# Sampled attention of a hybrid decoder step: seven places for selected pages, first pages asked for ahead, block choice by two sorts of eight

### What does this kernel compute?

```python
s_c = jnp.einsum('bqghd,bngd->bqghn', qg, kc) * scale          # kc, vc: 32 block sums of 64 cached rows each
p_c = masked_softmax(s_c, vis[None, :, None, None, :], (-1,))
o_c = jnp.einsum('bqghn,bngd->bqghd', p_c.astype(vc.dtype), vc)
imp = jnp.where(cand, jnp.sum(p_c, axis=3), -1.0)              # importance of each of the 32 blocks
_, top = lax.top_k(imp, min(N_SEL - 1, nb))                    # the 15 largest, and the current block
...                                                            # softmax over the chosen blocks' rows
o = g[..., 0:1] * o_c + g[..., 1:2] * o_s + g[..., 2:3] * o_w  # + a window of 512 rows
```

### What was edited?

Nothing changes in what is computed. (1) SyncE gets a program in the `prompt_attention` block: it asks there for summed pages c0, c1 and all four selected quarters and the window of request 0, while SyncE had nothing to do there before. Two of the summed places move into `xT`, whose content is kept in DRAM by then. (2) Selected quarters have seven places instead of four, used in rotation: quarter q of request b is number 4b + q and goes into place (4b + q) mod 7. So in turn b only quarter 3 of b + 1 is asked for after `pv0`; quarters 0 to 2 of b + 2 are asked for after `pvw`. (3) The order on SyncE becomes: page numbers of b + 2 ahead of the waits; after `summed`, c0; after `pv0`, the fourth quarter and c1; after `pvw`, window, new rows, c2, c3 and three selected quarters. (4) The loops are written out eight times on all engines. (5) The choice of blocks: eight largest (`max`), these replaced by -1e30 (`match_replace`), eight largest of the rest, the last of them overwritten (`memset`) so that seven remain, these replaced; every replaced block is chosen. It takes the place of five instructions over 128x1024 elements.

```diff
+    sel_slot = pages[0:4] + [pages[5], more[0], page_rows(qT_rows)]
+    slot = dict(w=pages[4], c0=page_rows(xT_rows[:, 0:2048]), c1=page_rows(xT_rows[:, 2048:4096]), c2=more[1], c3=more[2])
+    def page_numbers(first, n):
+        numbers = table[0:1, first:first + n].bitcast(I32)
+        return nc.values_load_multi_w_load_instructions(numbers, engines=[mybir.EngineType.SP], min_val=0, max_val=a["cache_kv_cmp"].shape[1] - 1)[1]
+    def load_summed(sp, q, four):
+        for j in range(4):
+            sp.dma_start(slot[f"c{q}"][:, j:j + 1, :], cmp_[ds(four[j], 1), :, :].rearrange("n t c -> t n c")).then_inc(landed[f"c{q}"], 16)
+    def load_selected(sp, i, four):
+        for j in range(4):
+            sp.dma_start(sel_slot[i % 7][:, j:j + 1, :], sel_[ds(four[j], 1), :, :].rearrange("n t c -> t n c")).then_inc(sel_landed[i % 7], 16)
...
@@ prompt_attention
+            @block.sync
+            def _(sp):
+                numbers = page_numbers(0, 8)
+                for q in range(2):
+                    load_summed(sp, q, numbers[4 * q:4 * q + 4])
+                for half in range(2):
+                    numbers = page_numbers(8 * half, 8)
+                    for q in range(2):
+                        load_selected(sp, 2 * half + q, numbers[4 * q:4 * q + 4])
+                load_window(sp, 0)
...
@@ sample_attention, SyncE
+                numbers = page_numbers(8, 8)
+                for q in (2, 3):
+                    load_summed(sp, q, numbers[4 * q - 8:4 * q - 4])
+                numbers = page_numbers(NPG, 12)
+                for i in (4, 5, 6):
+                    load_selected(sp, i, numbers[4 * i - 16:4 * i - 12])
+                new_rows(0)
+                numbers = page_numbers(NPG, 16)
+                sp.wait_ge(summed, 1)
+                settled(sp)
+                for q in Q:
+                    load_summed(sp, q, numbers[4 * q:4 * q + 4])
+                for b in range(LAST):
+                    after = b + 2 < DB
+                    if after:
+                        numbers = page_numbers((b + 2) * NPG, 16)
+                    fourth = page_numbers((b + 1) * NPG + 12, 4)
+                    if after:
+                        sp.wait_ge(summed, b + 2)
+                        settled(sp)
+                        load_summed(sp, 0, numbers[0:4])
+                    sp.wait_ge(PE.sem, PE.at("pv0", b))
                     settled(sp)
+                    load_selected(sp, 4 * b + 7, fourth)
+                    if after:
+                        load_summed(sp, 1, numbers[4:8])
                     sp.wait_ge(PE.sem, PE.at("pvw", b))
                     settled(sp)
+                    load_window(sp, b + 1)
+                    new_rows(b + 1)
+                    if after:
+                        for q in (2, 3):
+                            load_summed(sp, q, numbers[4 * q:4 * q + 4])
+                        numbers = page_numbers((b + 2) * NPG, 12)
+                        for q in range(3):
+                            load_selected(sp, 4 * b + 8 + q, numbers[4 * q:4 * q + 4])
...
@@ sample_attention, VectorE
-                    own(tt(gt, other, each, ALU.is_gt))
-                    own(tt(eq, other, each, ALU.is_equal))
-                    own(tt(eq, eq, const("earlier", NBLK, NBLK), ALU.mult))
-                    own(tt(gt, gt, eq, ALU.add))
-                    own(nc.vector.tensor_reduce(rank, gt, AX.X, ALU.add))
-                    DV.done("bias", nc.vector.tensor_scalar(bias, rank, NSEL - 1.5, NEG, ALU.is_gt, ALU.mult))
+                    own(nc.vector.max(top[:, 0, :], imp))
+                    own(nc.vector.match_replace(rest, top[:, 0, :], imp, GONE))
+                    own(nc.vector.max(top[:, 1, :], rest))
+                    own(nc.vector.memset(top[:, 1, NSEL - 9:8], GONE))
+                    own(nc.vector.match_replace(imp, top[:, 1, :], rest, GONE))
+                    DV.done("bias", nc.vector.tensor_scalar(bias, imp, 0.5 * GONE, NEG, ALU.is_gt, ALU.mult))
...
-                with pe.Fori(0, LAST) as b:
-                    turn(b, False)
-                turn(LAST, True)
+                for b in range(DB):
+                    turn(b, b == LAST)
```

More of the change, by code:

```diff
@@ L1001, in arrived, with rows_of @@
         def arrived(eng, name, b):
-            eng.wait_ge(landed[name], b * 64 + 64)
+            if name[0] == "s":
+                i = 4 * b + int(name[1])
+                eng.wait_ge(sel_landed[i % 7], i // 7 * 64 + 64)
+            else:
+                eng.wait_ge(landed[name], b * 64 + 64)
+        def rows_of(name, b):
+            return sel_slot[(4 * b + int(name[1])) % 7] if name[0] == "s" else slot[name]
         LAST = DB - 1
@@ L1009, in _ @@
             def _(sp):
[L1010 to L1030, removed]
-                    settled(sp)
[L1032 to L1046, removed]
+                def new_rows(b):
+                    sp.dma_start(vnew[0:TS, 0:1, :], o["kv_sel_sample"][0, b:b + 1, :, 1].rearrange("b t g d -> t b (g d)")).then_inc(v_in, 16)
+                    sp.dma_start(vnew[0:TS, 1:2, :], o["kv_win_sample"][0, b:b + 1, WIN - TS:WIN, 1].rearrange("b t g d -> t b (g d)")).then_inc(v_in, 16)
@@ L1160, in pv @@
                             for g in range(NKV):
-                                last = mm(bank[6][group(g), 0:HD], keys[:, group(g)], slot[f"s{q}"][:, j, head_cols(g)], start=q == 0 and j == 0, stop=False)
+                                last = mm(bank[6][group(g), 0:HD], keys[:, group(g)], rows_of(f"s{q}", b)[:, j, head_cols(g)], start=q == 0 and j == 0, stop=False)
                         PE.done(f"pv{q}", last)
@@ L1218, in turn @@
                     act.wait_ge(PE.sem, PE.before(b))
-                    AC.done("q", nc.scalar.copy(qb.unsqueeze(1), qrows[:, ds(b, 1), :, :]))
+                    AC.done("q", nc.scalar.copy(qb.unsqueeze(1), qrows[:, b:b + 1, :, :]))
                     def keys(n):
@@ L1257, in turn @@
                         src = bank[0][0:HD, 128:256].rearrange("p (j e q) -> p j e q", e=2, q=TS)[:, :, e, :]
-                        AC.done(f"out{e}", nc.scalar.copy(oT[64 * e:64 * e + 64, :, ds(b * TS + T, TS)], src))
+                        AC.done(f"out{e}", nc.scalar.copy(oT[64 * e:64 * e + 64, :, b * TS + T:b * TS + T + TS], src))
                     AC.turn()
                 take_sums(0)
-                with act.Fori(0, LAST) as b:
-                    turn(b, False)
-                turn(LAST, True)
+                for b in range(DB):
+                    turn(b, b == LAST)
             @block.vector
@@ L1316, in turn @@
                     DV.turn()
-                with dve.Fori(0, LAST) as b:
-                    own.body(b, OWN2)
+                for b in range(DB):
                     turn(b)
-                own.end(LAST)
-                turn(LAST)
-    OWN2 = 17
     sample_attention()
```

39 lines of the change are left out of this document (18 added, 21 removed).

### What does the profiler show before the change?

How to read it: one execution, slowest core, us unless ns; L and a number is a source line. 1 busy time by engine, 2 the same in 40 slices (tenths; PEclk the granted TensorE clock), 3 DMA queues, 4 the chain that set the end, 5 groups by cost and what they waited for, 6 DMA issues and landing times. The chain is left out here.

```text
span 2918.2 us, 61299 instructions
## 1 busy us (share of the span) xinstructions
PE 2554.3 (88%) x23034; PEld 2264.0 (78%) x23034; DVE 1476.4 (51%) x2685; ACT 1013.3 (35%) x1985; POOL 491.6 (17%) x649
## 2 busy tenths in 40 slices
PE   6897875766789879999999798989999899999899
PEld 4895662333479857777777698979999899999898
DVE  4553432534435346666665454356666433666632
ACT  3333322323333333333333333234444332444332
POOL 0000006554200034444434100000000000000000
PEclk9996556767789979999999899989999999999999
DMA  4840006575465223233323564334444444444443
GB/s 167 269 120 11 0 28 226 197 234 192 162 200 151 74 57 76 71 75 76 76 73 76 176 197 134 120 108 147 150 147 146 131 150 139 147 151 146 127 156 109
DMA packets 369858, 378.70 MB, mean 130 GB/s; under 512 B 37626, under 2 KB 329549, under 8 KB 368409
## 3 DMA queue, kind: packets, MB, share of 16 engines
q1 hardware_dynamic: 363956, 358.77, 40.3%
q0 software_dynamic: 1296, 13.11, 1.2%
q10 hardware_dynamic: 4438, 4.40, 0.6%
HBM read 356.53 MB, written 27.94 MB: 132 GB/s over the span
## 5 line engine op out<-in xcount | busy, mean ns | idle before, releaser
L228 DVE TENSOR_TENSOR ffn_lo<-ffn_raw,ffn_hi 128x1024 fp32r<-128x1024 f32 x264 | 319.5, 1223 | 366.9 <-ACT ffn_hi L224 366.7
L224 ACT CAST ffn_hi<-ffn_raw 128x1024 fp32r<-128x1024 f32 x264 | 275.6, 1048 | 558.1 <-PE banks L340 522.1
L340 PE MATMUL banks<-n_hi,ffn_hi 128*128 128x320 f32 x1408 | 437.9, 311 | 15.8 <-DVE ffn_lo L228 15.8
L340 PE MATMUL banks<-n_lo_ffn,ffn_hi 128*128 128x320 f32 x1408 | 436.8, 310 | 0.0
L340 PE MATMUL banks<-n_hi,ffn_lo 128*128 128x320 f32 x1408 | 436.6, 310 | 0.0
L340 PEld LDWEIGHTS banks<-n_hi,ffn_hi 128*128 128x128 f32 x1408 | 265.9, 189 | 17.2 <-issue 17.0
L340 PEld LDWEIGHTS banks<-n_lo_ffn,ffn_hi 128*128 128x128 f32 x1408 | 265.9, 189 | 0.0
L340 PEld LDWEIGHTS banks<-n_hi,ffn_lo 128*128 128x128 f32 x1408 | 265.8, 189 | 0.0
L340 PE MATMUL banks<-g_hi,ffn_hi 128*128 128x320 f32 x704 | 219.9, 312 | 13.5 <-DVE ffn_lo L228 13.5
L2117 POOL TENSOR_TENSOR gate_low<-work,gate_high 128x512 fp32r<-128x512 f32 x128 | 167.7, 1311 | 339.2 <-ACT gate_high L1998 339.1
L340 PE MATMUL banks<-g_lo,ffn_hi 128*128 128x320 f32 x704 | 218.9, 311 | 0.0
(11 more groups left out here) (437 smaller groups left out, 5768.9 us busy)
## 6 DMA issues: line engine op xcount, KB each, us to landing
ffn_raw<-w_up SPq DMA_DIRECT2D x176, 512.0 KB, 3.5
ffn_raw<-w_down SPq DMA_DIRECT2D x88, 512.0 KB, 3.3
ring_attention<-cache_kv_sel SPq DMA_DIRECT2D x128, 256.0 KB, 3.6
work<-w_in SPq DMA_DIRECT2D x128, 256.0 KB, 2.8
work<-cache_kv_cmp SPq DMA_DIRECT2D x96, 256.0 KB, 3.6
shift_raw<-w_in SPq DMA_DIRECT2D x48, 512.0 KB, 3.6
qkv_raw<-w_in SPq DMA_DIRECT2D x40, 512.0 KB, 4.6
merge_raw<-w_out SPq DMA_DIRECT2D x32, 512.0 KB, 3.4
```

What stands on the lines that cost most here:

```text
L224: self.nc.scalar.copy(self.hi[:, j % 4, :, 0:n], self.raw[:, j % 4, :, 0:n]).then_inc(self.rounded, 1)
L228: self.nc.vector.tensor_tensor(self.lo[:, j % 4, :, 0:n], self.raw[:, j % 4, :, 0:n], self.hi[:, j % 4, :, 0:n].bitcast(F32), ALU.subtract ...
L340: ins = nc.tensor.matmul(out, lhs, rhs, start=first and n == 0, stop=last and n == 2)
```

### How fast was the old version?

| | us |
|---|---|
| median of 3 runs | 2923.83 (2919.3 to 2931.64) |
| the profiled execution's own time | 2920.01 |
| its span in the trace | 2918.2 |
| `sample_attention` in it | 427 to 811 |

### What did the forecast say?

Waits, not a full engine, bound the sampled attention: TensorE waited for selected pages, later for the ranking. Gains 9.2 + 75.4 + 7.8 = 92.4 us off 2920.01 gave 2827.6, as a median 2831; range 2811 to 2864.

### Faster or slower?

Change in run time: -3.6%.

The changed kernel takes 2820.81 us (median of four runs, 2813.26 to 2824.34) against 2925.39 us of the kernel before (2919.3 to 2931.64): a ratio of 0.9643 with a 95% interval of 0.9629 to 0.9657, some 104.6 us less. The forecast was 2831, its range 2811 to 2864.

The account below looks back on a forecast made before the run.

Parts of the forecast that it names:

- The first S: Start of `tp0` in turn 0 of the sampled attention: forecast at 480.0 instead of 489.2, a gain of 9.2 us.
- The steady turn: Sampled attention, one `tp0` start to the next: 33 us instead of 45.56, six turns gaining 75.4 us.
- (b): SyncE's loop in a steady turn: page issues, page numbers, loads and three waits, 31 to 34 us.
- (a): TensorE's loop in a steady turn, no longer waiting for pages, with a higher clock: 28 to 33 us.
- (c): DMA loop in a steady turn: 36 pages, 9.44 MB, 30.4 us at 310 GB/s to 33.0 at 286.
- (d): Summed-page loop in a steady turn: c0 issued 0.3 us after its start, then POOL and block sums, 30 to 32 us.
- rival (1): Steady turn: the queue has gaps or SyncE is late; 36 to 42 us a turn, 2849 to 2885 us; chance 0.14.
- three marks of being wrong: TensorE waiting for POOL over 5 us a turn, SyncE never waiting for `summed`, VectorE's small instructions over 1 us.
- The last turn: Last turn of the sampled attention, to the end of `fin`: 39.5 us instead of 47.3, a gain of 7.8 us.
- (2): Rival: all transfers go at the best rate; turn of 29.5 to 31 us, 2810 to 2819 us; chance 0.09.
- (3): Rival: POOL locks VectorE out, small instructions waiting 4.2 us each; turn some 42.5 us, 2888 us; chance 0.05.
- (4): Rival: slower through written-out code, instruction blocks stopping TensorE; turn of 51 us, 2939 us; chance 0.03.

Follow-up runs that it names:

- e3: Changed kernel with the first pages asked for at the start of the sampled attention, not during the prompt attention: 2839.44 us.
- e9: Changed kernel with page numbers read once and GpSimd multiplying two of four pages of each group from request 2 on: 2799.39 us.
- e11: Changed kernel with page numbers read once and half the columns of selected and window pages loaded after the first filling: 2798.82 us.
- e8: Changed kernel with GpSimd multiplying only two of the four pages of each group from request 2 on: 2819.29 us.
- e10: Changed kernel loading only 256 of 512 columns of selected and window pages, on all 128 partitions, after the first filling: 2821.35 us.
- e5: Changed kernel with SyncE reading each page number once, 16 instead of 32 a turn: 2806.85 us.
- e6: Changed kernel with SyncE reading 12 more page numbers a turn, not used: 2842.13 us.
- e1: Kernel before with only the loops of the sampled attention written out, on all engines: 2928.36 us, ratio 1.0017.
- e7: Changed kernel loading only the first 64 of 128 rows of selected and window pages after the first filling: 2836.11 us.

### Why was the prediction right, and where it was off?

**The first S** was right in its two larger terms and at 480.14 against 480.0. GpSimd began at 430.90, 3.96 us earlier (forecast 3.9, a choice of the middle between 0 and 7.7, so that it came so near is luck), and at 458.53 for request 1 instead of 466.94, another 4.45 earlier (forecast 4.7). The third term, 0.6 for undisturbed multiplications, is also there (9.89 for eight against 5.59 for four), though the text had put part of it into the second term already. The 28 early DMAs cost nothing, as forecast. The 9.2 us were right as the gain of the first S on the kernel before. As the worth of the early part in the new order they are too small: e3 lost 22 us of S0, near the 25 that the text named for the case without cover.

**The ranking** took 1.95 us of VectorE in turn 3, and 2.69 at most, for the 2.6 forecast. The nearest row was the right one to choose: `max` 0.20, `match_replace` 0.27 with the loading of its eight values, `memset` 0.06. `bias` still has 0.18 to 1.31 us.

**The steady turn**: 32.03 for 33. The four loops were the right ones, and (b), the one with the highest bounds, sets the turn, but they lay less close together than written: the other three are 2.2 to 3.7 us below it. By loop:

- (a) TensorE 28 to 33: 28.6 by e9 and e11, in which no wait for pages or GpSimd above 0.3 us is left. The page waits and the ranking fell out as forecast, and the clock rose from 0.74 to 0.89.
- (b) SyncE 31 to 34: 32.1 of its own, in the changed kernel and in e8. The price of a load was open between 0.3 and 1.2 us: it goes by its count only in part, about 0.95 for 12 or 16 numbers and 0.30 for four. The changed kernel shows no wait for the sums after S0, which by the forecast's own mark means that (b) bounds.
- (c) DMA 30.4 to 33: too high. 336 GB/s in the row of 580 to 606 us and 332 over six turns of e9 are above the 310 that was taken as the best rate; 9.44 MB at 332 are 28.4 us. By e10 this loop doesn't bound. The Trainium skill ("DMA: Bandwidth & Descriptors", Bandwidth) puts a core's HBM limit near 358 GB/s, its share while both cores of a pair stream, an estimated 26.4 us a turn. The queue went from 310 toward it and, over a turn or more, did not reach it.
- (d) c0, GpSimd, sums, 30 to 32: from the issue of c0 to the next S 29.6 in the mean, 29.9 with the 0.3 in front. The step that failed here is "c0 issued at S + 0.3": only turn 0 had it. Because SyncE came to its wait 1.2 to 3.9 us after S, (d) was lengthened by that, to 33.3 in turn 3.

So the turn was the largest of the four loops, (b), handed on through (d): TensorE waited 18.6 us for GpSimd, which waited for pages, which waited for page numbers to be put into registers. "What is late next is no single thing" did not hold, for less work on SyncE shortened the turn (e5) and more lengthened it (e6), while fewer multiplications (e8) or bytes (e10) left SyncE's round at 32.0 to 32.3. The text had seen the cause, in rival (1) ("takes up c0 only after page numbers"), gave it T of 36 to 42, and left it out of the forecast's own loop (d). The choice of 33, "none runs without gaps", was 1.0 too long: SyncE ran nearly without them.

Of the forecast's three marks of being wrong, two came: SyncE shows no wait for `summed`, and single small instructions of VectorE take over 1 us. The first tells of the mechanism above; the second cost little. The third did not: TensorE waits 3.1 us a turn for GpSimd, under the 5.

**The last turn**: 9.4 for 7.8; the clock and the ranking gave somewhat more.

**"The loops written out cost nothing"** was off by a little: 4.7 us by e1, and T 0.5 longer. That is in the old order, in which SyncE had 11 us and more of waiting in every turn; what it costs in the new one, where SyncE has none, no run tells (an estimate stands in the last section). "What follows the stage hangs on its end alone" held in kind; the stretch itself moved by 7 us between the two profiled executions. From the sum's 7.2 us too little and these 7.1 us comes nearly all of the 14.4 us by which the profiled execution, 2813.26, lies under the 2827.6 forecast for it. The median, 2820.81, lies 10.2 under its 2831.

**The rivals.** (1) was right in that SyncE is late with c0, and its price was too high. (2) needed e5 to come true: 29.55. (3) fell: `pc` (L1311) took 0.29 to 1.36 us, the copy (now L1340) 0.17 to 1.27 and `bias` up to 1.31, each lengthened by no more than about one multiplication of 1.24, and never to 4.2. By the Trainium skill ("SBUF — State Buffer", Who interferes with whom) the engine that comes second is blocked for the whole instruction of the other. The trace agrees in these; the 4.21 us of the earlier trace rows came in none of the eight turns after. (4) fell by e1. (5) fell: no key transposes wait for selected pages.

### What carries over to other kernels?

Don't add up what parts of a change are worth: take each to the wait that covers it. The same ranking was worth 0.4 us a turn behind late pages and 5.9 without them. And count the round of the queue that issues by itself (numbers into registers, issues), then look whether it ever waits for what it feeds. Where it doesn't, its round is the turn, however much shorter the other loops are, and a faster engine behind it only runs ahead once, as in e8. Reading each page number only once gave 14 us more here.

### What did the runs show of the hardware?

- A page number costs SyncE about 0.27 us beside its load (4.22 us for twelve, less a load of 0.95), and the load goes by its count only in part. One line's instructions over the changed kernel (ns, smallest, median, largest):

```profile
L776 SPq FUSED_REGOPS  x256: 147/147/188, 252.8 to 669.8; - x128
L776 SPq TENSOR_LOAD <-work x25: 299/940/1232, 252.0 to 668.7; - x25
```

- A DMA to 64 partitions cost SyncE more than one of twice the bytes to 128: 0.51 us an issue for 0.38, and T rose by 2.3 us with 28% fewer bytes (e7). With as many left out by columns both stayed (e10).
- The queue kept up 332 GB/s over 172 us at a share of 0.94 (e9), where 310 was the best of before.
- Four issues take 1.88 us, but in some groups 2.7 to 2.95 (579.73, 596.34 and 610.18 above), where one issue takes about 1 us. Such issues come with the fetches of instruction blocks. In the six turns the kernel before has one issue over 0.6 us among 228, at 492.58, 0.5 us behind one of the 12 blocks of its stage. e1, which differs only in that its loops are written out, has ten, nine of them with the start of one of its 38 blocks at most 1.5 us before or during them (0.2 us before for 588.83). The changed kernel has 15, and 9.5 us of them in all lie above the usual 0.33, an estimated 1.6 us a turn of SyncE's round at most, since not all stand beside a block. That the blocks are what holds these issues up is made likely by e1 and not shown; the changed order with its loops kept was not run.
